# Last two residual tiles of each inner norm: summed by TensorE in the mean's bank, not by VectorE

### What is the reference?

```python
def layer_norm(x, g, b):
    mu = jnp.mean(xf, -1, keepdims=True)
    var = jnp.mean(jnp.square(xf - mu), -1, keepdims=True)
    return (xf - mu) * lax.rsqrt(var + LN_EPS) * g + b
...
    hp = layer_norm(DN_ALPHA * hp + mixer(hp), ln1_g[layer], ln1_b[layer])
    hp = layer_norm(DN_ALPHA * hp + swiglu(hp, ...), ln2_g[layer], ln2_b[layer])
```

### What was edited?

VectorE adds only the residuals of the first six output tiles to LSUM (18 adds per norm in place of 24). The mean of a chunk becomes three fp32 matmuls into one bank: ones times LSUM, ones times R of tile 6 and ones times R of tile 7. TensorE waits for those two residuals by the semaphores of the residual adds.

```diff
-                def unit(k, c, u, bank, summed):
+                def unit(k, c, u, bank, summed=None):
...
-                        if n is not None and n < LAST_LN:
+                        if n is not None and n < LAST_LN and summed is not None:
                             dve.wait_ge(res1, units[stage] + u + 4)
-                            dve.wait_ge(ln_acc, 24 * n + summed)
+                            dve.wait_ge(ln_acc, 18 * n + summed)
                             v.tensor_tensor(LSUM[:, CH[c]], LSUM[:, CH[c]], r, ALU.add).then_inc(ln_acc, 1)
...
-                    if n is not None:
+                    if n is not None and summed is not None:
                         dve.wait_ge(res, scaled[stage] + u + 1)
-                        dve.wait_ge(ln_acc, 24 * n + summed)
+                        dve.wait_ge(ln_acc, 18 * n + summed)
                         v.tensor_tensor(LSUM[:, CH[c]], LSUM[:, CH[c]], r, ALU.add).then_inc(ln_acc, 1)
...
-                    unit(KD - 2 + s, c, u, banks[bank], u + 3 if s else 3 * KD - 3)
+                    unit(KD - 2 + s, c, u, banks[bank])
...
-            def mean(n, c):
-                pe.wait_ge(ln_acc, 24 * n + 3 * KD - 3 + 2 * c + 2)
-                t.matmul(banks[3 + c][:, 0:CW], ones[:], LSUM[:, CH[c]], start=True, stop=True).then_inc(ln_mean, 1)
+            def mean(n, c, stage):
+                pe.wait_ge(ln_acc, 18 * n + 21)
+                last = 3 * KD - 6 + 2 * c + 1
+                if n % 2:
+                    pe.wait_ge(res1, units[stage] + last + 4)
+                else:
+                    pe.wait_ge(res, scaled[stage] + last + 1)
+                t.matmul(banks[3 + c][:, 0:CW], ones[:], LSUM[:, CH[c]], start=True, stop=False)
+                t.matmul(banks[3 + c][:, 0:CW], ones[:], R[:, KD - 2, CH[c]], start=False, stop=False)
+                t.matmul(banks[3 + c][:, 0:CW], ones[:], R[:, KD - 1, CH[c]], start=False, stop=True).then_inc(ln_mean, 1)
```

More of the change, by code:

```diff
@@ L2272, in out_stage @@
                     if i == 2:
-                        mean(n, 0)
+                        mean(n, 0, stage)
                     if i == 4:
-                        mean(n, 1)
+                        mean(n, 1, stage)
                 variance(n, 0)
                 variance(n, 1)
-                mean(n, 2)
+                mean(n, 2, stage)
             for l in range(LAYERS):
```

### What did one profiled run look like?

How to read it: one execution, slowest core, us unless ns; L and a number is a source line. 1 busy time by engine, 2 the same in 40 slices (tenths; PEclk the granted TensorE clock), 3 DMA queues, 4 the chain that set the end, 5 groups by cost and what they waited for, 6 DMA issues and landing times.

```text
span 3070.3 us, 53053 instructions
## 1 busy us (share of the span) xinstructions
PE 2932.1 (95%) x20016; PEld 2765.1 (90%) x20016; DVE 1578.5 (51%) x2260; ACT 959.8 (31%) x1929; POOL 1281.8 (42%) x1036
## 2 busy tenths in 40 slices
PE   9999998999999999989999999997989999999997
PEld 8999988899999999988787877785879999999997
DVE  6656567832322212367777777778683232221224
ACT  3333321311001101126777777777131100100111
POOL 5222212143333333325767667675304334333334
PEclk9999999999999999999999999998999999999998
DMA  3111110244434434324454444444011111111111
GB/s 109 43 42 42 35 41 29 83 130 150 137 123 146 141 123 144 108 71 115 120 139 124 126 140 132 122 135 121 28 28 48 48 48 41 48 48 41 48 53 72
DMA packets 381283, 270.51 MB, mean 88 GB/s; under 512 B 12484, under 2 KB 376721, under 8 KB 379092
## 3 DMA queue, kind: packets, MB, share of 16 engines
q1 hardware_dynamic: 372052, 264.08, 28.5%
q10 hardware_dynamic: 9088, 4.52, 0.5%
HBM read 244.76 MB, written 82.51 MB: 107 GB/s over the span
## 4 chain that ended last, share of the span: by engine, by line
PE 83%; DVE 8%; ACT 4%; issue 2%; POOL 2%; DMA 1%; SPq 0%; DVEq 0%; ACTq 0%; POOLq 0%
PE bank L1847 62%; PE bank L2025 6%; PE bank L2099 2%; PE bank L2040 2%; PE bank L2119 2%; PE bank L1870 1%; POOL E L816 1%; PE bank L2089 1%; DVE L L1578 1%; DVE E L1568 1%; ACT E L1065 1%; ACT L L1075 1%; PE bank L2077 1%; PE bank L2132 1%; PE bank L2241 1%
## 5 line engine op out<-in xcount | busy, mean ns | idle before, releaser
L719 POOL TENSOR_TENSOR WH<-RAW,zero 128x1024 fp32r<-128x1024 f32 (+1 forms) x170 | 317.5, 1868 | 1447.5 <-PE bank L1847 1366.8
L1847 PE MATMUL bank<-XH,WH 128*128 128x352 f32 x2688 | 879.4, 327 | 13.1 <-DVE XL L1747 7.1
L1847 PE MATMUL bank<-XH,WL 128*128 128x352 f32 x2688 | 866.6, 322 | 0.0
L1847 PE MATMUL bank<-XL,WH 128*128 128x352 f32 x2688 | 866.5, 322 | 0.0
L1847 PEld LDWEIGHTS bank<-XH,WH 128*128 128x128 f32 x2688 | 508.6, 189 | 18.3 <-issue 14.0
L1847 PEld LDWEIGHTS bank<-XH,WL 128*128 128x128 f32 x2688 | 509.7, 190 | 0.5
L1847 PEld LDWEIGHTS bank<-XL,WH 128*128 128x128 f32 x2688 | 507.9, 189 | 0.0
L1847 PE MATMUL bank<-HH,WH 128*128 128x352 f32 x1344 | 436.8, 325 | 11.0 <-DVE R L1680 8.3
L1786 DVE TENSOR_TENSOR HF<-SG,bank 128x352 f32<-128x352 f32 x132 | 68.6, 521 | 721.3 <-PE bank L1847 713.3
L1847 PE MATMUL bank<-HH,WL 128*128 128x352 f32 x1344 | 434.5, 323 | 0.0
L1847 PE MATMUL bank<-HL,WH 128*128 128x352 f32 x1344 | 434.3, 323 | 0.0
(11 more groups left out here) (288 smaller groups left out, 4388.3 us busy)
## 6 DMA issues: line engine op xcount, KB each, us to landing
k_by_sample<-in_cache_k_dram SPq DMA_DIRECT2D x64, 512.0 KB, 5.0
v_by_sample<-in_cache_v_dram SPq DMA_DIRECT2D x64, 512.0 KB, 5.8
PK<-k_by_sample SPq DMA_DIRECT2D x128, 256.0 KB, 3.3
PV<-v_by_sample SPq DMA_DIRECT2D x128, 256.0 KB, 4.4
RAW<-in_ffn_w_gate_dram SPq DMA_DIRECT2D x44, 512.0 KB, 3.8
RAW<-in_ffn_w_up_dram SPq DMA_DIRECT2D x44, 512.0 KB, 3.8
RAW<-in_ffn_w_down_dram SPq DMA_DIRECT2D x32, 512.0 KB, 4.0
RAW<-in_ab_w_in_dram SPq DMA_DIRECT2D x24, 512.0 KB, 3.8
```

What stands on the lines that cost most here:

```text
L719: nc.gpsimd.tensor_tensor(WH[slot][:, 0:kb, :], RAW[slot][:, 0:kb, :], zero[:].to_broadcast([P, kb, P]), ALU.add).then_inc(w_split, 1)
L1847: last = t.matmul(to[:, 0:CW], w[slot][:, k, :], x[:, k, CH[c]], start=n == 0, stop=n == 3 * kb - 1)
```

### How fast was the old version?

| | |
|---|---|
| time, median of 3 runs | 3071.74 us (3071.2 to 3072.61) |
| the profiled execution | 3072.03 us, span 3070.3 us |
| TensorE (PE) busy | 2932.1 us, 95% |
| VectorE (DVE) busy | 1578.5 us, 51% |
| ScalarE (ACT) busy | 959.8 us, 31% |
| GpSimd (POOL) busy | 1281.8 us, 42% |
| chain that ended last | PE 83%, DVE 8%, ACT 4% |
| mean granted clock of TensorE | 0.981 |

### What was predicted before the run?

TensorE was taken to set the pace in the tail up to VectorE's reciprocal: 2.36 us added less 0.55 us regained, 1.8 us in each of three norms, 5.4 us on 3071.7. Predicted 3077.2 us, range 3075.0 to 3080.2 us.

### Did it help?

New time over old: 1.0019, so close to no change.

| | before | after |
|---|---|---|
| time, median of 15 runs each | 3071.74 us | 3077.38 us (3072.96 to 3079.93) |
| ratio to before | 1 | 1.0019, 95% interval 1.0013 to 1.0026 |
| the profiled execution | 3072.03 us, span 3070.3 us | 3073.86 us, span 3072.1 us |
| TensorE busy | 2932.1 us | 2946.7 us |
| VectorE busy | 1578.5 us | 1568.3 us |

The change costs 5.6 us, 0.19%; the interval times 3071.74 is 4.0 to 8.0 us. VectorE is busy 10 us less, most of it the 18 sums of 0.53 us that are gone. TensorE is busy 15 us more, of which the 18 added matmuls, at 0.59 us, are 10.6 us.

A forecast was written before the change was run, and what follows sets the result against it.

The forecast's parts named there:

- the five sums taken off it ahead of the reciprocal of chunk 0 buy nothing: Tail, before VectorE's reciprocal: VectorE waits for TensorE there, so five of the six sums removed save no time.
- the four fp32 matmuls added ahead of the last product: Means of chunks 0 and 1: each grows by 1.18 us, so the reciprocal comes 2.36 us later per norm.
- The sixth sum: VectorE's sum behind the reciprocal: on the chain there, so dropping it returns about 0.55 us per norm.
- just about fits: Mean of chunk 2: 1.77 us beside 2.35 us of weight subtractions, with some tenths of a us to spare.
- its one doubt: Mean of chunk 2 at half clock: about 3.5 us, centring held back over 1 us per norm, up to 3081 us.
- 1.8 us each was forecast: All behind the mean of chunk 2, next stage's first product included: shifted by 2.36 - 0.55 = 1.8 us per norm.
- Forecast +5.4 us: Whole kernel: 1.8 us per norm over three norms, giving 3077.1 us, 0.18% slower.
- nothing behind takes up the shift: After each norm: the 1.8 us shift, next stage's first product included, passes in full to the end.
- The rival named: Tail: VectorE limits it, six sums at 0.55 us return per norm, 3062 us; faster by over 0.2% had chance 0.04.

### Why was the prediction right, and the step in it that failed?

**What bounds the tail.** The tail of an output stage is its last two output tiles, done in three chunks of 352 positions. TensorE makes the products, the means and the variances, and VectorE adds the residuals (0 to 5), centres each chunk by its mean and takes the reciprocal of the deviation that ScalarE's square root gives. The prediction said that in the tail VectorE waits for TensorE, so that the five sums taken off it ahead of the reciprocal of chunk 0 buy nothing. Right. With the sums dropped and no matmul added (the means leave out the last two tiles) the kernel took 3067.67 us against 3069.47 us of the kernel before on the same chip (ratio 0.9986 to 1.0004), where 18 sums of 0.55 us would be 9.9 us; its reciprocals stand 14.51, 13.05 and 15.94 us after the norm's first mean, the same as before, and the wait ahead of the first of them grew from 0.42 to 1.55 us. In the second norm it was close: the kernel before has 0.09 us between VectorE's work and the reciprocal.

**The main cause.** The prediction said that the four fp32 matmuls added ahead of the last product, 0.59 us each, bring the reciprocal 2.36 us later in each of three norms. Right, and this is the main cause of the measured loss: in the changed kernel the reciprocal came 2.42, 2.40 and 2.41 us later. With the change made for chunks 0 and 1 alone the kernel took 3076.35 us, 6.9 us more than before (ratio 1.0014 to 1.0035). With the change made for chunk 2 alone it took 3068.58 us, 0.9 us less (0.9988 to 1.0006). The matmuls lie on the chain because behind the last product come ScalarE's rounding of a weight tile (1.06 us) and the square root, and VectorE's reciprocal waits for that.

A matmul of 352 columns in fp32 takes 0.59 us on TensorE here, and one of fp32r 0.16 us (3.88 us for 24). The Trainium skill, in FP8 and Floating Point Precision, section Matmul Precision (TensorE Precision Notes), gives true fp32 four passes through the array; the trace agrees roughly, with 0.59 us against 4 times 0.16 us. The profile records each of these fp32 matmuls as two, 0.295 us apart.

**What comes back.** The sixth sum, behind the reciprocal, was to be worth 0.55 us per norm. Right: with the sums dropped alone the centring of chunk 2 came 0.56, 0.57 and 0.56 us earlier.

**The step that failed.** The prediction said that the mean of chunk 2, at 1.77 us, "just about fits" beside the 2.35 us of VectorE's two weight subtractions, and put its one doubt into that mean running at half clock. It doesn't fit reliably, and for another reason: it stands in TensorE's order behind the variance of chunk 1, and the forecast had no term for when that variance ends. Its matmuls alone, in the second and third norm; columns are the window, its length, PE busy, PEld busy (weight loads), clock, DMA share, GB/s. Before:

```profile
1361.92:1366.92 5.00, 5.00 (x16) 2.95 (x16) 1.00 0.00 0
2263.07:2268.07 5.00, 5.00 (x16) 2.95 (x16) 1.00 0.00 0
```

After:

```profile
1360.69:1367.38 6.69, 6.69 (x16) 3.81 (x16) 0.74 0.00 0
2264.05:2271.96 7.91, 7.91 (x16) 4.48 (x16) 0.63 0.00 0
```

The same 16 records took 5.00 us at the full 2.4 GHz before, and 6.69 and 7.91 us with part of them at 1.2 GHz after. (In the first norm they took 6.51 us before and 6.69 us after.) The variance then ended later than VectorE's last residual add (residual 5), the mean began only behind it, its three matmuls ran at full speed (0.59 us each), and VectorE waited 0.65 and 1.30 us for them (in the first norm 0.08 us lay between its work and the centring, too short to be named as a wait). One matmul of 0.59 us would have ended 1.18 us sooner, which covers the wait of 0.65 us and all but 0.12 us of that of 1.30 us. With the change made for chunks 0 and 1 alone, where the mean of chunk 2 is one matmul and VectorE keeps the sixth sum, a variance of 7.92 us brought no wait. So in the profiled execution of the changed kernel the sixth sum's 0.55 us was spent again in two of the three norms, and the shifts of the centring were 2.02, 2.56 and 3.24 us where 1.8 us each was forecast. The kernel with the change for chunk 2 alone shows the same thing in its second norm (variance 7.86 us, wait 1.81 us).

**The sum.** Forecast +5.4 us, measured +5.6 us, with an interval from 4.0 to 8.0 us. The agreement is better than the account behind it, and in part luck: the profiled execution has 7.8 us at the centrings, which lies in the interval too. The prediction also said that nothing behind takes up the shift, and that nearly held. The first product of the next stage ran faster after than before (in the first norm 5.5 us against 6.5), but VectorE's next reciprocal, that of chunk 1, still came 2.03, 2.57 and 3.24 us later. From the first mean of the first norm to the end the profile has 2517.6 us against 2510.8 us, so 6.8 of the 7.8 us were left; which step took up the last 1.0 us wasn't followed. How often the mean of chunk 2 comes late over many executions isn't known from one profile of each kernel. Nor is it shown that the change lowers the clock of the variance: in the second norm TensorE's idle time ahead of it is 3.75 us in both kernels, and one granted full speed and the other didn't.

**The other side.** The rival named was that VectorE limits the tail, with 3062 us. It is refuted by the kernel with the sums dropped and no matmul added, and from the other side by one with all sums kept and each mean's matmul done three times: it took 3078.31 us against 3069.47 us (ratio 1.0021 to 1.0049), with its reciprocals where those of the changed kernel are, to 0.01 us. VectorE's sums, kept or dropped, don't move the reciprocal. On the slow side, up to 3081 us was named for a mean at half clock; the part of it that occurred is the wait behind the variance, 1.95 us in the profiled execution.

### What carries over to other kernels?

Moving work from an engine that waits to the engine that it waits for was paid in full here: 12 matmuls of 0.59 us ahead of the last product moved what follows by 7.2 us, and 15 of the 18 sums saved gave nothing. Before taking work off an engine, look in its timeline for the next wait behind that work: if it names the other engine, the saving ends there. A short operation that "fits beside" another has to be placed in its own engine's order first, as what stands ahead of it there can be late.

### What did the runs show of the hardware?

The same variance of chunk 1, 8 matmuls of 352 columns in 16 records, took from 5.00 to 7.92 us in the different norms and kernels, after TensorE had been idle for 2.32 us (first norm) or 3.75 us. The length of the idle time doesn't order them: after 3.75 us there are 5.00 us (clock 1.00, twice in the kernel before) as well as 7.91 us (clock 0.63, in the kernel after). The Trainium skill, in TensorE: Matmul & The Clock Gate, Part 1: The HAM clock gate, says that the slow stretch varies from run to run, the same kernel having 6, 11 or 14 slow matmuls at its start. Here the stretch stands behind an idle time in the middle of the kernel; the trace agrees in kind, with 0 to 2.9 us added to a stretch of 5.00 us. An estimate for a short stretch behind an idle time should carry that spread.
